# Upper half's first norm as one scaling, the adaLN shift as a bias behind the projection, upper convolutions ahead of the lower norm

**Trace summary.** The page is one execution under the profiler, slowest core; times in us unless marked ns, Lnnn a source line. Parts: engine busy times, 40 slices in busy tenths (PEclk is TensorE's granted clock), DMA queues, the critical chain, the costliest instruction groups (busy, mean ns, idle before and its releaser), DMA issues.

```text
span 720.3 us, 9537 instructions; the slowest of 8 cores (716.3 to 720.3 us)
## 1 busy us (share of the span) xinstructions
PE 607.8 (84%) x3100; PEld 275.1 (38%) x3100; DVE 475.3 (66%) x559; ACT 403.9 (56%) x498; POOL 143.1 (20%) x177
## 2 busy tenths in 40 slices
PE   0356786986269989999999999999999999999992
PEld 0122232454113434444444444434644443444441
DVE  1255989799496658968997889755053457789113
ACT  1447689877932578756555446464243476766311
POOL 2001000100100100322232202101011028876202
PEclk9997897998657999999999999999999999999997
DMA  8997813591996534785334545996539466999923
GB/s 182 222 196 203 125 26 58 78 167 20 186 194 206 78 45 83 111 144 93 62 60 73 95 74 149 154 159 108 99 58 154 81 118 96 210 211 155 166 42 116
DMA packets 23335, 87.46 MB, mean 121 GB/s; under 512 B 2805, under 2 KB 3061, under 8 KB 22264
## 3 DMA queue, kind: packets, MB, share of 16 engines
q0 software_dynamic: 18720, 63.58, 54.7%
q1 hardware_dynamic: 4568, 23.27, 10.2%
HBM read 144.11 MB, written 6.30 MB: 209 GB/s over the span
## 4 chain that ended last, share of the span: by engine, by line
PE 52%; DVE 18%; ACT 10%; issue 9%; DMA 9%; DVEq 1%; POOL 0%; ACTq 0%; POOLq 0%
PE psum_all L738 17%; PE psum_all L789 8%; DMA sb_wring<-wada 5%; PE psum_all L889 5%; DVE ft_p L1660 4%; DMA sb_wring<-win 3%; PE psum_all L493 3%; PE psum_all L875 3%; PE psum_all L668 3%; PE psum_all L725 2%; PE psum_all L545 2%; DVE ft_p L1663 2%; PE psum_all L852 2%; PE psum_all L530 2%; DVE ft L1597 1%
## 5 line engine op out<-in xcount | busy, mean ns | idle before, releaser
L738 PE MATMUL psum_all<-h,sb_wring 128*128 128x512 bf16 x768 | 169.8, 379 | 5.0 <-DVE xres L1478 2.1
L738 PEld LDWEIGHTS psum_all<-h,sb_wring 128*128 128x128 bf16 x768 | 74.4, 98 | 97.5 <-issue 10.4
L1194 ACT ACTIVATE ft<-psum_all,sb_pp 128x1024 f32<-128x1024 f32 x48 | 57.4, 1200 | 55.4 <-PE psum_all L738 55.3
L1597 DVE SCALAR_TENSOR_TENSOR ft<-psum_all,sb_pp,ft 128x1008 f32<-128x1008 f32 x48 | 60.7, 1264 | 23.1 <-ACT ft L1194 23.0
L1600 DVE SCALAR_TENSOR_TENSOR ft<-psum_all,sb_pp,ft 128x1008 f32<-128x1008 f32 x48 | 60.9, 1268 | 5.0
L789 PE MATMUL psum_all<-hid,sb_wring 128*128 128x512 bf16 x240 | 53.3, 379 | 0.9 <-DVE hid L1587 0.9
L451 PE MATMUL psum_all<-sb_csil,sb_wring 128*128 128x2 bf16 x384 | 12.2, 164 | 47.8 <-DMA sb_wring<-wada 34.9
L1660 DVE SCALAR_TENSOR_TENSOR ft_p<-psum_all,sb_pp,ft_p 128x510 f32<-128x510 f32 x48 | 35.7, 744 | 16.2 <-ACT ft_p L1261 16.2
L358 POOL DMA_DIRECT2D sb_wring<-wup x36 | 20.0, 555 | 122.7 <-PE psum_all L668 45.7
L875 PE MATMUL psum_all<-h_p,sb_wring 128*128 128x512 bf16 x192 | 42.6, 379 | 1.4 <-DVE ft_p L1663 1.4
L875 PE MATMUL psum_all<-h_p,wring 128*128 128x512 bf16 x192 | 42.2, 379 | 1.2 <-DVE ft_p L1663 1.2
(11 more groups left out here) (192 smaller groups left out, 1059.2 us busy)
## 6 DMA issues: line engine op xcount, KB each, us to landing
sb_wring<-wup POOLq DMA_DIRECT2D x36, 512.0 KB, 7.5
sb_wring<-wada POOLq DMA_DIRECT2D x24, 512.0 KB, 13.4
x<-xs SPq DMA_DIRECT2D x4, 2048.0 KB, 17.1
sb_wring<-wdn POOLq DMA_DIRECT2D x19, 384.0 KB, 12.7
sb_wring<-win POOLq DMA_DIRECT2D x14, 512.0 KB, 14.6
wring<-wup POOLq DMA_DIRECT2D x12, 512.0 KB, 9.3
wring<-wdn POOLq DMA_DIRECT2D x13, 384.0 KB, 13.9
xres<-xs SPq DMA_DIRECT2D x4, 1024.0 KB, 19.5
```

Source lines behind the costliest of these rows:

```text
L738: ins = pe.matmul(ps[:, b + t, :], lhsT=wcol(s, k, h), rhs=h2[:, k, cols(t)], start=k == 0, stop=k == 7)
L1194: act.activation(out=ft[:, o, h, :], in_=wide(b), func=AF.Identity, bias=pp[:, pcols("fb", fc)], scale=pp[:, pcols("fw", 48 + fc)]).then_i ...
L1597: dve.scalar_tensor_tensor(out=sv[:, :, 1:64], in0=pv[:, :, 0:63], scalar=pp[:, pcols("fw", fc)], in1=sv[:, :, 1:64], op0=ALU.mult, op1=AL ...
```

**Timings so far.**

| what | value |
|---|---|
| time, median of 3 runs | 721.35 us (720.76 to 721.36) |
| the profiled execution | 721.86 us, span 720.3 us on the slowest core (cores 716.3 to 720.3) |
| busy in the span | PE 84%, DVE 66%, ACT 56%, POOL 20% |
| chain that ended last, by engine | PE 52%, DVE 18%, ACT 10%, issue 9%, DMA 9% |
| chain that ended last, DMA by line | sb_wring<-wada 5%, sb_wring<-win 3% |

**Computes.**

```python
def rms_norm(x, gain):
    xf = x.astype(jnp.float32)
    y = xf * lax.rsqrt(jnp.mean(xf * xf, axis=-1, keepdims=True) + EPS)
    return (y * gain.astype(jnp.float32)).astype(x.dtype)

def mixer(h, h0_fwd, h0_bwd, p):
    z = h @ p["w_in"]
    xr, yr, u, v = jnp.split(z, [LRU_WIDTH, 2 * LRU_WIDTH, 2 * LRU_WIDTH + SGU_WIDTH], axis=-1)
    xc = dw_conv(xr, p["lru_conv_w"], p["lru_conv_b"], LRU_CONV_LEFT)      # width 4
    hf = rglru_direction(xc, h0_fwd, ..., False)     # gates: xc times block weights, tanh, scan
    hb = rglru_direction(xc, h0_bwd, ..., True)
    ...

def layer(x, mod, h0_fwd, h0_bwd, p, grid):
    sh1, sc1, g1, sh2, sc2, g2 = jnp.split(mod, N_MOD, axis=-1)            # mod = silu(c) @ w_ada + b_ada
    h = rms_norm(x, p["norm1"]) * (1 + sc1) + sh1
    o, hf, hb = mixer(h, h0_fwd, h0_bwd, p)
    x = x + g1 * o
    h = rms_norm(x, p["norm2"]) * (1 + sc2) + sh2
    return x + g2 * conv_ffn(h, p, grid), hf, hb
```

**Change tried.** The upper half (x3, x2) is no longer normed in place and then modulated: one VectorE operation per feature tile (`scaled`) multiplies x by the scale and by the reciprocal root and writes `h_hi`, without the shift. The scale's modulation tiles (4 to 7) are loaded and multiplied first, and tiles 0 to 3, which make the shift, between the projections. The shift goes through the projection by itself (`betas`: `w_in` times the shift, two columns) and is added by ScalarE as a bias when it evacuates the upper projections of every m. The two convolutions of the upper half for m = 0 and 1 stand ahead of the lower half's norm on VectorE; the loads of x1 and x0 are released by modulation tile 2.

```diff
 NSLOT, NSLOT2 = 6, 12
 MODB = 7
-MODS = [(0, 8), (8, 12), (12, 16), (16, 20), (20, 24)]
+MODS = [(0, 4), (8, 12), (12, 16), (16, 20), (20, 24), (4, 8)]
+SC = 5
 UNITS = [(slice(1024, 2048), 1), (slice(0, 1024), 0), (slice(0, 1024), 1)]
 HALVES = [("hi", slice(1024, 2048)), ("lo", slice(0, 1024))]
...
 TAPS = (1, 3, "far")
-NDVE = {3: 5, 2: 5, 1: 8, 0: 5}
-
-NBANK = {3: 4, 2: 5, 1: 3, 0: 2, "h": 3}
+NDVE = {3: 8, 2: 8, 1: 8, 0: 5}
+
+NBANK = {3: 4, 2: 5, 1: 3, 0: 2, "h": 6}
 def pcols(name, i=0, n=1):
...
             if t == 3:
                 sp.dma_start(out=flat(xh), in_=xh_d).then_inc(*x_in["h"].up("x", 16))
-        sp.wait_ge(*p_mod.at(7))
+        sp.wait_ge(*p_mod.at(2))
         for t in (1, 0):
             sp.dma_start(out=flat(xt[t]), in_=xs_d[t]).then_inc(*x_in[t].up("x", 16))
...
-    wseq = [wada_d[u] for u in range(8)] + [win_d[0], win_d[1], win_d[2], win_d[3]] + [wada_d[u] for u in range(8, 12)]
+    wseq = [wada_d[u] for u in range(4, 8)] + [win_d[0]] + [wada_d[u] for u in range(4)] + [win_d[1], win_d[2], win_d[3]] + [wada_d[u] for u in range(8, 12)]
     wseq += [win_d[4], win_d[5], wada_d[12], wada_d[13], win_d[6], win_d[7], wada_d[14], wada_d[15]]
     wseq += [wada_d[u] for u in range(16, 20)] + [wout_d[m] for m in range(4)]
     wseq_up = [wup_d[j] for j in range(NUP)]
...
         def sums1(t):
             b = NBANK[t]
-            bank(b, (v_xn, (t, 7)))
+            bank(b, (v_h if t >= 2 else v_xn, (t, 7)))
             for k in range(8):
                 pe.wait_ge(*a_sq.at((("n1", t), k)))
                 pe.matmul(ps[:, b, :], lhsT=ones_bf[:], rhs=sq1[:, k, :], start=k == 0, stop=k == 7).then_inc(
...
         def sums_h():
             b = NBANK["h"]
-            bank(b, (v_xn, "h"))
+            bank(b, (v_h, "h"))
             pe.wait_ge(*a_sq.at("h"))
             for k in range(8):
                 ins = pe.matmul(ps[:, b, 0:2], lhsT=ones_bf[:], rhs=sqh[:, k, :], start=k == 0, stop=k == 7)
             ins.then_inc(*p_norm.up("h"))
-        def xr_h(b):
+        def xr_h():
+
+            b, s = NBANK["h"], held["xr"][1]
+            bank(b, (a_xr, (1, "h")), (a_beta, 0))
+            pe.wait_ge(*v_h.at("h"))
+            for m in range(2):
+                for k in range(8):
+                    ins = pe.matmul(ps[:, b, 4 + 2 * m:6 + 2 * m], lhsT=wcol(s, k, m), rhs=hh[:, k, :], start=k == 0, stop=k == 7)
+                ins.then_inc(*p_xr.up((m, "h")))
+
+        def betas(m0, b):
             s = held["xr"][1]
-            bank(b, (a_xr, (0, "h")))
-            pe.wait_ge(*v_h.at("h"))
-            for k in range(8):
-                ins = pe.matmul(ps[:, b, 0:2], lhsT=wcol(s, k, 0), rhs=hh[:, k, :], start=k == 0, stop=k == 7)
-            ins.then_inc(*p_xr.up((0, "h")))
+            pe.wait_ge(*v_mod.at("shb"))
+            for m in (m0, m0 + 1):
+                c0 = 8 + 2 * (m % 2)
+                for k in range(8):
+                    ins = pe.matmul(ps[:, b, c0:c0 + 2], lhsT=wcol(s, k, m), rhs=shb[:, k, :], start=k == 0, stop=k == 7)
+            ins.then_inc(*p_beta.up(m0))
         held = {}
         def xr(m, t, b):
-            if t == 3 and m % 2 == 0:
-                held["xr"] = take()
             li, s = held["xr"]
             hb = h_hi if t >= 2 else h_lo
             bank(b, (a_xr, (m, "hi" if t >= 2 else t if m < 2 else 1)))
...
         pe.wait_ge(*v_set.at("ones_bf"))
         pe.wait_ge(*a_set.at("csil"))
+        bank(MODB, (v_mod, (SC, 1)))
+        mod(4, MODB)
+        mod(5, MODB)
+        sums1(3)
+        mod(6, MODB)
+        mod(7, MODB)
+        sums1(2)
+        sums_h()
+        held["xr"] = take()
+        xr(0, 3, 1)
+        xr(1, 3, 3)
         bank(MODB, (v_mod, (0, 1)))
         mod(0, MODB)
         mod(1, MODB)
-        sums1(3)
+        xr(0, 2, 0)
         mod(2, MODB)
+        xr(1, 2, 2)
+        xr_h()
         mod(3, MODB)
-        sums1(2)
-        sums_h()
-        for u in range(4, 8):
-            mod(u, MODB)
-        xr(0, 3, 1)
-        xr(0, 2, 0)
-        xr_h(2)
-        xr(1, 3, 1)
-        xr(1, 2, 0)
+        betas(0, NBANK["h"])
         sums1(1)
         pe.wait_ge(*gates_in.at("gw"))
         gate(0, 0)
...
         xr(1, 1, 1)
         xr(0, 0, 2)
         xr(1, 0, 0)
+        held["xr"] = take()
+        bank(A + 1, (a_beta, 2))
+        betas(2, A + 1)
         xr2(2, 1)
         gate(0, 1)
         xr2(2, 0)
...
             act.activation(out=xc[:, m % 3, src], in_=srcs, func=AF.Identity, bias=pp[:, pcols("cb", m)],
                            scale=pp[:, pcols("cw", 8 + m)]).then_inc(*a_xr.up((m, key)))
+        def betas(m0, b):
+
+            act.wait_ge(*p_beta.at(m0))
+            for m in (m0, m0 + 1):
+                c0 = 8 + 2 * (m % 2)
+                act.activation(out=xrb[:, m:m + 1], in_=ps[:, b, c0:c0 + 1], func=AF.Copy).then_inc(*a_beta.up((m, "raw")))
+                act.activation(out=xcbias[:, m:m + 1], in_=ps[:, b, c0:c0 + 1], func=AF.Identity, bias=pp[:, pcols("cb", m)],
+                               scale=pp[:, pcols("cw", 8 + m)]).then_inc(*a_beta.up(m0 if m % 2 else (m, "c")))
+            act.wait_ge(*a_beta.at(m0))
+
         def xr_hi(m, b):
             act.wait_ge(*p_xr.at((m, 3)))
             act.wait_ge(*p_xr.at((m, 2)))
-            evac(m, "hi", slice(W, 2 * W), wide(b))
-
-        def xr_left():
-            act.wait_ge(*p_xr.at((0, "h")))
-            act.activation(out=xr_a[:, 0, W:W + 2], in_=ps[:, 2, 0:2], func=AF.Copy).then_inc(*a_xr.up((0, "h")))
+            act.activation(out=xr_a[:, m % 2, 2 + W:2 + 2 * W], in_=wide(b), func=AF.Identity, bias=xrb[:, m:m + 1]).then_inc(
+                *a_xr.up((m, "hi", "a")))
+            act.activation(out=xc[:, m % 3, W:2 * W], in_=wide(b), func=AF.Identity, bias=xcbias[:, m:m + 1],
+                           scale=pp[:, pcols("cw", 8 + m)]).then_inc(*a_xr.up((m, "hi")))
+
+        def xr_left(m):
+            act.wait_ge(*p_xr.at((m, "h")))
+            act.activation(out=xr_a[:, m, W:W + 2], in_=ps[:, NBANK["h"], 4 + 2 * m:6 + 2 * m], func=AF.Identity,
+                           bias=xrb[:, m:m + 1]).then_inc(*a_xr.up((m, "h")))
         def xr_one(m, t, b):
-            if (m, t) == (0, 1):
-                act.wait_ge(*v_conv.at((0, "hi", "far")))
+            if t == 1:
+                act.wait_ge(*v_conv.at((m, "hi", "far")))
             act.wait_ge(*p_xr.at((m, t)))
             evac(m, t, slice(t * T, t * T + T), ps[:, b, :])
...
         norm1(3)
         norm1(2)
         rstd("h", "h", ps[:, NBANK["h"], 0:2], float(D))
+        betas(0, NBANK["h"])
+        xr_left(0)
+        xr_hi(0, 0)
+        xr_left(1)
+        xr_hi(1, 2)
+        norm1(1)
         act.wait_ge(*v_mod.at(("norm1", 1)))
-        modulate(3)
-        modulate(2)
-        xr_hi(0, 0)
-        xr_left()
-        norm1(1)
-        xr_hi(1, 0)
         norm1(0)
         xr_one(0, 1, 3)
         xr_one(1, 1, 1)
...
         xr_one(0, 0, 2)
         xr_one(1, 0, 0)
         act.wait_ge(*v_conv.at((0, "lo", "far")))
+        betas(2, A + 1)
         xr_hi(2, PBANK["xr", 2, "hi"])
         tanh(0, 1, "r")
         tanh(0, 1, "i")
...
             name, src = HALVES[hf]
             dst = xc[:, c % 3, src]
             dve.wait_ge(*a_xr.at((c, "hi")))
-            dve.wait_ge(*a_xr.at((c, 0 if c < 2 and hf else "h" if c == 0 else 1)))
+            dve.wait_ge(*a_xr.at((c, 1 if c >= 2 else 0 if hf else "h")))
             was = None
             for tap in TAPS:
                 if was is not None:
...
                 dve.tensor_scalar(out=hb[:, k, cols(t)], in0=xt[t][:, k, :], scalar1=w1[:, k, 0:1], scalar2=modT[:, k, 0:1],
                                   op0=ALU.mult, op1=ALU.add).then_inc(*v_h.up((t, k)))
+        def scaled(t):
+
+            dve.wait_ge(*a_rstd.at(("n1", t)))
+            for k in range(8):
+                dve.scalar_tensor_tensor(out=h_hi[:, k, cols(t)], in0=xt[t][:, k, :], scalar=w1[:, k, 0:1],
+                                         in1=ps[:, NBANK[t], :], op0=ALU.mult, op1=ALU.mult).then_inc(*v_h.up((t, k)))
+
         bias_rows()
-        norm1(3)
-        norm1(2)
-
+        mod(SC, MODB)
+        dve.wait_ge(*v_mod.at((SC, 1)))
+        scale(w1, 8, "norm1")
+        dve.wait_ge(*v_mod.at(("norm1", 1)))
+        scaled(3)
+        scaled(2)
         dve.wait_ge(*a_rstd.at("h"))
         dve.tensor_tensor(out=xh[:], in0=xh[:], in1=ps[:, NBANK["h"], 0:2].unsqueeze(1).to_broadcast([128, 8, 2]),
                           op=ALU.mult).then_inc(*v_xn.up("h"))
+        dve.wait_ge(*v_xn.at("h"))
+        dve.tensor_tensor(out=hh[:], in0=xh[:], in1=w1[:, :, 0:1].to_broadcast([128, 8, 2]), op=ALU.mult).then_inc(*v_h.up("h"))
         mod(0, MODB)
         dve.wait_ge(*v_mod.at((0, 1)))
-        scale(w1, 8, "norm1")
-        dve.wait_ge(*v_mod.at(("norm1", 1)))
-        modulate(3)
-        modulate(2)
-        dve.wait_ge(*v_xn.at("h"))
```

(11 more changed lines are left out.)

**Effect.** Run time went up by 0.57%.

The changed kernel takes 725.29 us against 721.39 us for the kernel before, a ratio of 1.0057 (95% interval 1.0040 to 1.0075): 3.9 us slower. The profiled execution has a span of 723.5 us on its slowest core (715.2 to 723.5 us over the cores; 716.3 to 720.3 before).

What follows compares the result with a forecast made beforehand. Loads bound the front; later TensorE, busy 15.56 of 16 us from 92 to 108 us, absorbs little. Gates 5 us later, the load's 1 us and about 1.5 us regained gave 4.5 us slower: 726 us, range 722.5 to 729.5.

Steps and rivals of the forecast that it cites:

- The wait moves the projection behind the lower convolution and costs the second gates 5 us: Tile 2's upper projection on TensorE: runs after ScalarE's reads, ahead of the gates, which start near 97.3 instead of 92.4 us.
- 0.8 had been summed: ScalarE's four small reads of the shift's products ahead of the upper projection: about 0.2 us each, 0.8 us together.
- about 5 had been taken: TensorE's sixteen multiplications ahead of the gates: about 5 us, from a group that took 5.15 us after idle time.
- The lower half's load, now requested behind modulation tile 2 and so behind three projection groups, would land about 1 us later: Ahead of the lower norm's squares: x load requested 0 to 2 us later, about 1 us.
- About 1.5 us of the delay would be regained after the gates: Behind the late gates: about 1.5 us regained later, though TensorE is busy 15.56 of 16 us from 92 to 108 us.
- the sum of +4.5 us: Whole kernel: gates 5 us later, with the load's 1 us and about 1.5 us regained later, gives 4.5 us.
- the last two terms: The lower half's load about 1 us later, and about 1.5 us regained later.
- The upper convolution of tile 1, moved into idle time ahead of the lower norm, wins little: VectorE before 87.08 us: about 5 us of work removed, little won since the lower convolution also needs the last lower projection's evacuation.
- The single scaling is hidden behind loads: Front, up to the first upper projection: the kernel waits on loads, so what one-operation scaling saves is mostly hidden.

**Why the prediction was right about the loss, and where two of its terms were not.**

The main cause of the 3.9 us (721.39 to 725.29 us) is one wait on TensorE. The change puts the shift's products for tiles 2 and 3 of the recurrent branch into the PSUM bank that the upper projection of tile 2 writes next; ScalarE reads them only behind its wait for the lower convolution of tile 0, so that projection no longer runs in the gap ahead of that convolution's end but behind it, ahead of the second gates (the gate multiplications of tile 0's lower half). Two runs show it from both sides. With the products in another bank and everything else of the change left in, the kernel took 721.04 us, against 721.99 us for the kernel before in the same series, 0.9987 (0.9970 to 1.0005). With only a wait for that convolution added on TensorE to the kernel before, it took 725.82 us, 1.0061 (1.0038 to 1.0085).

Point by point:

- **The wait moves the projection behind the lower convolution and costs the second gates 5 us: right in mechanism, a little small.** On the slowest core TensorE idled 5.68 us and multiplied from 91.33 to 97.58 us. The gates need the cast of the lower convolution; from the start of that cast to the gates it was 1.05 us in the kernel before, 1.06 us with the products in the other bank and 6.66 us with the change, as the median of the cores' own intervals: 5.6 us for the wait. The four small reads took 0.86 us (90.47 to 91.33 us; 0.8 had been summed), the group behind the idle time 6.25 us on that core (about 5 had been taken; 5.00 to 6.25 over the cores). The gates themselves came 3.65 us later than in the kernel before (95.59 against 91.94 us), as their cast came 1.7 us sooner.
- **Part of the price is TensorE's clock.** Behind the idle time the sixteen multiplications of the slowest core ran at a granted clock of 0.54; with the products in the other bank, right behind other multiplications, the same sixteen ran at 1.00 in 3.69 us. That is 2.6 us of the 6.25. This agrees with the Trainium skill, "TensorE: Matmul & The Clock Gate", section "Part 1: The HAM clock gate", by which TensorE's clock is halved when it has idled and rises again once it is kept busy.
- **Two columns hold a whole bank.** The shift's products are two columns wide for each tile, yet the projection had to wait for their reader. In this kernel that is so because its semaphores guard banks and not columns, and the trace shows what the wait is, 5.68 us of idle TensorE. The Trainium skill, "PSUM — Partial Sum Buffer", section "PSUM bank collisions raise a hardware error", has the rule to guard by bank and quadrant and not by address; no run here tried what happens without it. What the runs show is the other way out: another bank.
- **The lower half's load, now requested behind modulation tile 2 and so behind three projection groups, would land about 1 us later: wrong.** It was requested at 46.3 us (median of the cores; 46.6 us before), because those groups were done in time, and the squares of x1, which wait for it, started at 57.80 us instead of 58.55 us. The term of +1 us measured -0.75 us; in the kernel with the other bank, whose front is the same, the load was requested at 46.1 us and the squares started at 58.56 us, so the runs show a shift between none and that, and no delay.
- **About 1.5 us of the delay would be regained after the gates: wrong in place.** No row stood behind this term. The gates are 3.65 us late as the median of the cores, the first `y` projection 3.4 us, the end of the span 3.25 us, so at most 0.4 us is regained. The relief comes ahead of the gates instead: the norm of x1 starts 1.3 us sooner (64.35 instead of 65.69 us) and the cast ahead of the gates 1.7 us sooner (89.18 instead of 90.89 us); in the kernel with the other bank the cast is 1.0 us sooner. By these medians the parts are about +5.6 us for the wait, -1.7 ahead of it and -0.4 behind it, where +5, +1 and -1.5 had been taken. So the loss and its cause were foreseen, but that the sum of +4.5 us came so near +3.9 is in part luck: the last two terms err in opposite directions.
- **The upper convolution of tile 1, moved into idle time ahead of the lower norm, wins little: right.** With it put back behind the lower norm (in the kernel whose products are in the other bank) the time was 721.54 instead of 721.04 us, a difference that the runs do not resolve. The move rids VectorE of 5 us of work ahead of the lower convolution, which then waits 4.5 us for the evacuation of tile 0's last lower projection.
- **The single scaling is hidden behind loads: right as far as the traces show it.** The first upper convolution started about 3 us sooner (54.35 against 57.17 us as medians of the cores), and the squares of x1 still waited 2.42 us on the slowest core for their load. No run leaves the single scaling out by itself, so its worth is not shown. All of the change without its wait is worth 0.95 us (721.99 to 721.04 us), with an interval that holds zero.

**What to carry to other kernels.**

A small temporary result needs a bank of its own choice: before parking it in PSUM, look at who writes that bank next and behind which waits its reader stands in its own program, because an in-order engine carries every earlier wait into the bank. Work that fills a gap on TensorE can cost more than its own length when it is pushed out of it: here it took 3.7 us in the gap, where it delayed nothing, and 5.0 to 6.25 us on the path, behind idle time and at a lower granted clock. And moving an operation into idle time helps only up to the next thing that the freed place waits for; look for that second wait before counting the operation's length as a gain (here 5 us of work moved, and about half a microsecond gained, less than the runs resolve).

**What was not expected of the hardware.**

After a gap of 5.68 us in which TensorE did nothing, the granted clock was 0.54 on average over the group that followed, 6.25 us for the sixteen multiplications that took 3.69 us at 1.00 without the gap. So the group behind the wait cost more on the slowest core than the 5 us that had been forecast from a group in the front of the kernel before; that group stood behind 2.18 us of idle time and ran at 0.69, in 5.15 us. The length of the gap alone does not order the cores: in the changed kernel the gaps were 4.8 to 6.5 us long, and the slowest group, 6.25 us, does not stand behind the longest.
